# One gate projection moved into the first steps of an attention loop, and the fills behind it into later steps

**Profiler page.** One profiled execution on the slowest core, in us unless ns is written; L12 is line 12 of the kernel. 1 busy time (PEld: TensorE's weight loads), 2 busy tenths in 40 slices (PEclk: granted clock), 3 DMA queues, 4 the chain that ended last, 5 costly groups with the idle time before them and its releaser, 6 DMA issues.

```text
span 1295.0 us, 17500 instructions
## 1 busy us (share of the span) xinstructions
PE 1274.3 (98%) x6418; PEld 1076.7 (83%) x6418; DVE 768.6 (59%) x1248; ACT 548.9 (42%) x909; POOL 33.2 (3%) x40
## 2 busy tenths in 40 slices
PE   9999899999999999999999999999999999999997
PEld 7887797998888888888888888888998888888886
DVE  7876687466444444322784896798867522455334
ACT  5655665444222223222563654677543222222221
POOL 4000000000000000000000000000000000000002
PEclk9999999999999999999999999999999999999998
DMA  5232112112333333333234332423112322332332
GB/s 197 82 98 82 34 33 105 59 51 97 97 97 97 97 97 114 106 105 102 93 98 121 94 95 83 118 77 115 50 53 95 98 97 97 98 95 94 104 97 82
DMA packets 37067, 119.91 MB, mean 93 GB/s; under 512 B 4492, under 2 KB 6668, under 8 KB 37008
## 3 DMA queue, kind: packets, MB, share of 16 engines
q1 hardware_dynamic: 35744, 116.93, 28.5%
q0 software_dynamic: 544, 1.58, 0.4%
q10 hardware_dynamic: 720, 0.60, 0.1%
HBM read 111.74 MB, written 2.11 MB: 88 GB/s over the span
## 4 chain that ended last, share of the span: by engine, by line
PE 92%; DVE 5%; ACT 1%; issue 1%; DMA 0%; ACTq 0%; DVEq 0%
PE bank L905 28%; PE bank L906 28%; PE bank L907 28%; PE bank L1006 2%; PE bank L1099 1%; DVE tiles L2153 1%; PE bank L1431 1%; DVE arena L2156 1%; DVE w_lo L2153 1%; DVE probsT L2153 1%; DVE tiles L2156 1%; PE bank L1128 0%; PE bank L1144 0%; DMA aside_raw<-in_stream 0%; PE bank L1391 0%
## 5 line engine op out<-in xcount | busy, mean ns | idle before, releaser
L2153 DVE TENSOR_TENSOR w_lo<-raw_slab,w_hi 128x1024 fp32r<-128x1024 f32 x198 | 242.3, 1224 | 269.6 <-ACT w_hi L1549 268.7
L905 PE MATMUL bank<-u_hi,w_hi 128*128 128x512 f32 x824 | 322.8, 392 | 0.0
L907 PE MATMUL bank<-u_hi,w_lo 128*128 128x512 f32 x824 | 321.0, 390 | 0.0
L906 PE MATMUL bank<-u_lo,w_hi 128*128 128x512 f32 x824 | 320.9, 389 | 0.0
L1549 ACT ACTIVATE w_hi<-raw_slab 128x1024 fp32r<-128x1024 f32 x198 | 208.8, 1055 | 184.5 <-PE bank L907 180.3
L905 PE MATMUL bank<-arena,w_hi 128*128 128x512 f32 (+1 forms) x692 | 261.0, 377 | 1.6 <-DVE tiles L2153 0.6
L906 PE MATMUL bank<-arena,w_hi 128*128 128x512 f32 (+1 forms) x692 | 259.3, 375 | 0.0
L907 PE MATMUL bank<-arena,w_lo 128*128 128x512 f32 (+1 forms) x692 | 259.2, 375 | 0.0
L907 PEld LDWEIGHTS bank<-u_hi,w_lo 128*128 128x128 f32 x824 | 154.6, 188 | 32.6
L905 PEld LDWEIGHTS bank<-u_hi,w_hi 128*128 128x128 f32 x824 | 154.8, 188 | 31.6 <-issue 0.9
L906 PEld LDWEIGHTS bank<-u_lo,w_hi 128*128 128x128 f32 x824 | 154.8, 188 | 30.4
(11 more groups left out here) (273 smaller groups left out, 1469.2 us busy)
## 6 DMA issues: line engine op xcount, KB each, us to landing
raw_slab<-in_stream SPq DMA_DIRECT2D x198, 512.0 KB, 3.4
aside_raw<-in_stream SPq DMA_DIRECT2D x8, 512.0 KB, 5.7
arena<-arena SPq DMA_DIRECT2D x32, 128.0 KB, 2.3
residual<-in_xT SPq DMA_DIRECT2D x8, 256.0 KB, 6.5
out_hT<-residual SPq DMA_DIRECT2D x12, 128.0 KB, 1.7
arena<-forget_rows SPq DMA_DIRECT2D x8, 128.0 KB, 2.3
tiles<-in_pT POOLq DMA_DIRECT2D x2, 256.0 KB, 3.0
tiles<-bias_rows POOLq DMA_DIRECT2D x1, 512.0 KB, 4.5
```

The lines of the kernel that those rows point to most:

```text
L905: pe.matmul(o, ws[0], xs[0], start=first, stop=False)
L906: pe.matmul(o, ws[0], xs[1], start=False, stop=False)
L907: return pe.matmul(o, ws[1], xs[0], start=False, stop=last)
L2153: return nc.vector.tensor_tensor(o, a, b, op)
```

**Timings so far.**

| | before |
|---|---|
| median of three runs | 1297.55 us (1297.18 to 1297.94) |
| span of the profiled execution | 1295.0 us |
| TensorE matmul busy | 1274.3 us (98%) |
| VectorE busy | 768.6 us (59%) |
| ScalarE busy | 548.9 us (42%) |
| share of TensorE in the chain that ended last | 92% |

**Reference program.**

```python
c_q, c_kv, k_rope, m_q, m_k, m_v, m_o, m_i, m_f = split_cols(u @ w_in[i], IN_SIZES)
q = (rms_norm(c_q, q_norm[i]) @ w_uq[i]).reshape(B, S, MLA_HEADS, QK_HEAD_DIM)
kv = (rms_norm(c_kv, kv_norm[i]) @ w_ukv[i]).reshape(B, S, MLA_HEADS, QK_NOPE_DIM + V_HEAD_DIM)
q_nope, q_pe = q[..., :QK_NOPE_DIM], q[..., QK_NOPE_DIM:]
k_nope, v = kv[..., :QK_NOPE_DIM], kv[..., QK_NOPE_DIM:]
q_pe = apply_rope(q_pe, cos[:, :, None], sin[:, :, None])
...
mla_out = causal_mla(q, k, v)
qk = jax.nn.silu(causal_dwconv(jnp.concatenate([m_q, m_k], axis=-1), conv_w[i], conv_b[i]))
...
hm = mlstm_chunkwise(mq.reshape(hd), mk.reshape(hd), m_v.reshape(hd),
                     m_i + gate_bias_i[i], m_f + gate_bias_f[i])
hm = rms_norm(hm, mlstm_norm[i].reshape(MLSTM_HEADS, MLSTM_HEAD_DIM)).reshape(B, S, MLSTM_WIDTH)
mlstm_out = jax.nn.sigmoid(m_o) * hm
mix = jnp.concatenate([mla_out, mlstm_out], axis=-1) @ w_out[i]
```

**Change tried.** The projection of the last output gate (`mo3`) leaves the `DENSE` sequence and becomes the fill of steps 0 to 3, two of its eight blocks at a time. Most fills up to step 11 move back by one to four steps, kn1 and qn1 by one; the conversions of two slabs and the split of the first rotary queries move from steps 3, 9 and 3 to 6, 11 and 7. VectorE's scaling of the gate is done where the loop takes fills, and `near_bias` ahead of the loop.

```diff
-DENSE = [f"m{c}{h}" for h in range(ML_H) for c in "qko"]
+DENSE = [f"m{c}{h}" for h in range(ML_H) for c in "qko"][:-1]
...
-          ("exp0", 1), ("exp1", 1), ("exp2", 1), ("out1", KD), ...
+          ("mo3", 1), ("exp0", 1), ("exp1", 1), ("exp2", 1), ("out1", KD), ...
...
-EXPANSIONS = {0: "qpe0", 1: "qpe1", 3: "v0", 5: "v1", 7: "v2", 8: "v3", 10: "kn0", 11: "qn0", 13: "kn1", 14: "qn1",
+EXPANSIONS = {4: "qpe0", 5: "qpe1", 6: "v0", 8: "v1", 9: "v2", 10: "v3", 12: "kn0", 13: "qn0", 14: "kn1", 15: "qn1",
               16: "qpe2", 17: "qpe3", 19: "kn2", 20: "kn3", 21: "qn2", 23: "qn3"}
...
+LAST_GATE_AT = (0, 1, 2, 3)
 GATE_TANH = {4: 2, 10: 3}
 FILLS = {"first": ({step: (key, 0, KD) for step, key in EXPANSIONS.items()}
+                   | {step: ("mo3", 2 * n, 2 * n + 2) for n, step in enumerate(LAST_GATE_AT)}
...
-FIRST_CONVERT = {3: "exp0", 9: "exp1", 22: "exp2"}
-ROTARY_SPLIT = {3: 0, 19: 1}
+FIRST_CONVERT = {6: "exp0", 11: "exp1", 22: "exp2"}
+ROTARY_SPLIT = {7: 0, 19: 1}
...
+        elif key == "mo3":
+            use(key, own, slab(key), (sem.gate_in, ML_H))
...
             for i, name in enumerate(DENSE):
                 if name[1] == "o":
-                    if name == "mo3":
-                        near_bias()
                     out_gate(i // 3)
-                    if i < len(DENSE) - 1:
-                        slab_lo(SLAB0[name] + 1)
+                    slab_lo(SLAB0[name] + 1)
                     continue
...
+            near_bias()
             dve.wait_ge(sem.gate_cols_done, 1)
...
             def first_taken(key):
-                if key[:3] == "qpe":
+                if key == "mo3":
+                    out_gate(ML_H - 1)
+                elif key[:3] == "qpe":
                     qpe_taken(key)
```

More of the change, by code:

```diff
@@ L65 @@
 CONV = [f"m{c}{h}" for h in range(ML_H) for c in "qk"]
-DENSE = [f"m{c}{h}" for h in range(ML_H) for c in "qko"]
+DENSE = [f"m{c}{h}" for h in range(ML_H) for c in "qko"][:-1]
 PHASES = [("mv", 4), ("rg", 1), ("cq0", 1), ("cq1", 1), ("ckv", 1)] + [(key, 1) for key in DENSE] + [
-          ("exp0", 1), ("exp1", 1), ("exp2", 1), ("out1", KD), ("glu_rest", 2 * KF1 - 4), ("down1", 3 * KD), ("proj", 2), ("ple", KD),
+          ("mo3", 1), ("exp0", 1), ("exp1", 1), ("exp2", 1), ("out1", KD), ("glu_rest", 2 * KF1 - 4), ("down1", 3 * KD), ("proj", 2), ("ple", KD),
           ("dq0", 1), ("dk0", 1), ("dv", 4), ("dq1", 1), ("dk1", 1), ("dq2", 1), ("dk2", 1), ("dq3", 1), ("dk3", 1),
@@ L1736, in _ @@
             for i, name in enumerate(DENSE):
-                if i < len(DENSE) - 1:
-                    slab_hi(SLAB0[name] + 1)
+                slab_hi(SLAB0[name] + 1)
                 if i == 0:
```

**Estimate beforehand.** TensorE, busy 98% of the span, was taken to bound the kernel, its work unchanged. Idle of about 2.3 + 0.9 = 3.2 us against 4.74 gave a gain of 1.5 us: 1296.0 us, range 1294.2 to 1298.2.

**Outcome.** Change in run time: +0.2%.

| | before | after |
|---|---|---|
| median, 21 runs each | 1297.15 us (1296.26 to 1297.94) | 1299.08 us (1298.15 to 1301.39) |
| ratio to before | | 1.002, 95% interval 1.0014 to 1.0026 |
| span of the profiled execution | 1295.0 us | 1297.9 us |
| TensorE matmul busy | 1274.3 us | 1275.9 us |
| VectorE busy | 768.6 us | 768.2 us |

The change makes the kernel slower by 1.93 us between the medians and by 2.42 us (0.2%) between the means, on which the ratio goes; its runs spread more widely. The profiled execution of after took 1299.67 us, so its trace shows a little more than the median lost.

What follows compares the result with a forecast made beforehand.

Steps and rivals of the forecast that it cites:

- the wait at step 3: At the transpose opening step 3: TensorE arrives at 123.7 and waits about 2.3 us for the first exponential and VectorE's gating.
- what is left of the old waits: Behind step 3: fills moved to steps 4 to 15 remove most idle time, leaving perhaps 0.5 to 1.2 us, taken as 0.9.
- the old 4.74: TensorE's idle time in us in the kernel before, from the first score to 160 us; most of it should vanish.
- The forecast's way to a slower end: Steps 6 and 7: conversion and rotary split delay transposes by 1.50 us, close fill pairs lose half a microsecond each; about 1299 us.

**Why the prediction was wrong.**

**The main cause.** The change moved waits instead of removing them. It starts the loop 5.6 us earlier, but ScalarE's first exponential stays at 125.1 us, and TensorE waits 2.25 us for it, and for VectorE's gating behind it, at the transpose of step 3, with the last quarter of the gate projection stuck behind that wait. With the gate projection in three parts instead of four, all ahead of the wait, TensorE waits 0.88 us, the clock stays full, and the kernel took 1297.27 us, 0.48 above before in place of 1.93. That is three quarters of the loss, from the wait and the low clock behind it together. The second cause is two pairs of fills in neighbouring steps (v1 and v2 in 8 and 9, kn0 and qn0 in 12 and 13), where the second fill waits 1.21 and 1.49 us until the first is out of their bank. With kn0 moved to step 11 as well the kernel took 1296.53 us, the same as before within the noise. The pair v1 and v2 was not tested by itself. The forecast had allowed for the wait at step 3; what it missed is the waits of the fills and the clock.

**Right: the wait at step 3.** About 2.3 us was forecast, from the release at 126.0 and TensorE's arrival at 123.7. It measured 2.25, released at 126.02. That the last quarter could not fill it was seen too, so the largest single wait was forecast and is not the step that failed.

**Wrong: what is left of the old waits.** The prediction took 0.9 us for all waits behind step 3, on the ground that more fills in steps 4 to 15 would cover the old 4.74. This is the term that failed: it measured 0.63 + 1.21 + 1.49 + 0.36 = 3.69 us. The transposes did stop waiting, as argued, but the fills themselves began to. Each pair of close fills was priced at about half a microsecond (in before the one such wait, in steps 10 and 11, cost 0.36). Steps 9 and 13 are dearer, since a head's context is handed over there and VectorE takes the fill last. In before the same two handovers already cost 0.81 us each, at the transposes that follow, in steps 10 and 14; TensorE's rows there:

```profile
144.00 0.66 PE L1099 MATMUL bank<-square,tiles 128*128 128x128 f32 x4 [0.81 <-DVE probsT L2153]
...
154.58 0.66 PE L1099 MATMUL bank<-square,tiles 128*128 128x128 f32 x4 [0.81 <-DVE probsT L2153]
```

So 1.62 us of the old waits did not vanish: they came back as 2.70 us ahead of the fills of these steps. VectorE's rows in the kernel after, in step 13:

```profile
152.55 0.75 DVE L2159 SCALAR_TENSOR_TENSOR early<-bank,cols,tiles 128x512 f32<-128x512 f32 x1 [0.32 <-ACT early L1802]
153.22 0.68 DVE L2159 SCALAR_TENSOR_TENSOR tiles<-bank,tiles 128x512 f32<-128x512 f32 x1
153.82 0.08 DVE L2159 DVE_READ_ACCUMULATOR tiles<-bank,tiles 128x1 f32 x1
153.82 0.42 DVE L2156 TENSOR_TENSOR probsT<-bank,probsT 128x256 fp32r<-128x256 f32 x1
154.16 0.68 DVE L2156 TENSOR_TENSOR u_lo<-bank,u_hi 128x512 fp32r<-128x512 f32 x1
```

The context, the gating and the low half of a transpose come first, 1.6 us, and only then the low half of kn0 (`u_lo`), which ends at 154.84, just ahead of TensorE's start on qn0 at 154.99. In before no fill stood in step 9, and the one in step 13 had its predecessor two steps ahead. For step 13 a run shows it: with kn0 in step 11, VectorE has taken it at 149.9, qn0 starts without a wait and 1.50 us become 0.34. For step 9 it is argued from the same order of VectorE's work.

**Missing: the clock.** The prediction gave the 2.3 us wait no price beyond itself. In the profiled execution the clock was at half for 3.4 us behind it. With nine matmuls of no use in that wait, 2.20 us long, and all else equal, the clock stayed full and the loop's part up to the last wait of the MLA half was 1.19 us shorter. Between the means of all runs the difference is about 0.55 us, and the slowest run is at 1299.96 in place of 1301.39 us.

**The sum.** Forecast was 3.2 - 4.74 = -1.5 us. With 3.69 for 0.9 the named waits alone come to 5.94 - 4.74 = +1.2, and the clock adds about 0.55. That this makes +1.8, close to the +1.93 between the medians, is partly luck: with the nine matmuls in the wait and the clock full, the same part of the loop was still 2.07 us longer than before, not 1.2. By its trace, idle time and the nine matmuls together take 1.51 us more there than the idle time of before, since short pieces come to the named waits, and the other matmuls take 0.56 us more from start to start. So the change did add to TensorE's matmul time, which the forecast had put at nothing; why is open.

**The forecast's way to a slower end** had the conversion and the rotary split in steps 6 and 7 delay the transposes by 1.50 us. In the kernel after no transpose waited for the split. VectorE's conversion (137.10 to 138.33) did hold up the gating behind it, for which a score in step 7 waited 0.63 us. But in the kernel with v1 moved into step 7 TensorE waited 2.23 us for that split, through a semaphore that counts the splits in a fixed order.

**What to carry to other kernels.**

Work moved forward to fill a gap must stand ahead of the wait in program order (here a last quarter moved ahead of it cut 2.25 us to 0.88); what stands behind it fills nothing, and starting a loop earlier only lengthens the wait if its first release hangs on another engine's chain. When fills share a bank, price each pair by the consumer's whole queue in that step, not by the takeover alone (here 0.34 us in a quiet step and 1.50 behind a head's handover), and put the empty step where that queue is longest. A counting semaphore fixes an order: an operation moved behind another one delays everyone who waits for the later count.

**What the runs showed of the hardware.**

In this loop TensorE stood idle four times for 2.23 to 2.25 us. Three times (in the kernel after, and ahead of v1 in the two kernels that have v1 in step 7) about 3.4 us at half clock followed, and once, at step 3 in one of the kernels with v1 in step 7, none. Behind the loop's waits of 1.50 us and less the clock stayed at 1.00 in every profile here. So such a wait carried a chance of low clock and not a fixed price, which fits the spread of the runs (3.2 us for the change, 1.7 before) and their mean granted clock: 0.9977 for the gate projection in three parts, which has no such wait, 0.9970 for the change, which has one, and 0.9961 and 0.9954 for the two kernels with v1 in step 7, which have one and two.

The Trainium skill, page "TensorE: Matmul & The Clock Gate", section "What's actually happening", says that the number of slow matmuls is "run-variable". It says that of a kernel's start; what these traces show, for a wait in the middle, is that the low clock comes behind one wait of 2.25 us and not behind another.
